# A two-layer hybrid block on one core: half of the second layer's gated merge is placed between the steps of the recurrence and of attention

## The edit

Half of layer 1's merge is moved ahead: 16 of its 32 chunks. The unit order of that layer becomes 4 to 7, then 0 to 3, so that pooling and convolution come first. Chunks 0 to 7 go into the eight steps of the recurrence, chunks 8 to 15 into the eight pairs of attention. Each is cut in two parts, four gate matmuls and then four gate and two branch matmuls, which stand around the state matmuls, the transposes or the weighted values. Gate and branch share a PSUM bank: bank 7 for chunks 0 to 7, banks 0 and 1 in turn for the rest. Their gate is (1 + tanh(x/2)) / 2, with the bias halved once at the start. Layer 1's accumulator lies in the latent slot, whose layout is packed for it, so the slot is free for expert weights only after the output projection. The accumulator of both layers is no longer cleared; the first half of the chunks is written in place of added. Layer 0's merge keeps its place.

```diff
+MERGE = (tuple(range(8)), (4, 5, 6, 7, 0, 1, 2, 3))
+EARLY_MERGE = (0, 4)
...
-            given[held[LATENT]] = given[n - U_EXP + U_GATE]
+            given[held[LATENT]] = given[n - U_EXP + (U_OUT + 1 if EARLY_MERGE[n // UNITS] else U_GATE)]
...
-        accT = A[:, 0:4096].rearrange("p (k t) -> p k t", k=KD)
+        accT = (A[:, 0:4096].rearrange("p (k t) -> p k t", k=KD), lat[:, 4096:6144].rearrange("p (k t) -> p k t", k=KD))
...
+        def early_bank(chunk):
+
+            return 7 if chunk < 8 else chunk % 2
...
                     sp.wait_ge(*aav_p.at(m[1], N_ATT[m[1]]))
+                    if EARLY_MERGE[m[1]]:
+                        sp.wait_ge(*o_p.at(m[1], 2 * TOUT[m[1]]))
...
                         if layer == 0:
                             later_modulation(e - 1, 0, 4)
+                        else:
+                            early_merge(layer, 2 * s + d, 0)
                         pe.wait_ge(*p_ok.at(layer, e))
...
+                        if not emits(layer, s):
+                            early_merge(layer, 2 * s + d, 0)
                         pe.wait_ge(*kw_ok.at(layer, st))
...
                         last.then_inc(st_p.sem, 1)
+                        if not emits(layer, s):
+                            early_merge(layer, 2 * s + d, 1)
...
+                    if layer == 1:
+                        early_merge(layer, 8 + n, 0)
                     pe.wait_ge(*at_ok.at(layer, n + 1))
...
                     last.then_inc(aav_p.sem, 1)
+                    if layer == 1:
+                        early_merge(layer, 8 + n, 1)
...
+            def early_merge(layer, chunk, part):
+
+                pos, c = chunk // 4, chunk % 4
+                n, wg, wb = gate_weights(layer, pos)
+                size = TOUT[layer] * P
+                b = bank[early_bank(chunk)]
+                if part == 0:
+                    if c == 0:
+                        w_need(n)
+                    if chunk >= 1 and chunk != 8:
+                        pe.wait_ge(*mprod_ok.at(layer, chunk if chunk < 8 else max(chunk - 1, 8)))
+                    for k in range(4):
+                        mm(b[:, 0:size], wg[:, k, c * P:(c + 1) * P], hT[:, k, 0:size], start=(k == 0), stop=False)
+                else:
+                    for k in range(4, KD):
+                        last = mm(b[:, 0:size], wg[:, k, c * P:(c + 1) * P], hT[:, k, 0:size],
+                                  start=False, stop=(k == KD - 1))
+                    last.then_inc(mgate_p.sem, 1)
+                    for k in range(2):
+                        last = mm(b[:, size:2 * size], wb[:, k, c * P:(c + 1) * P],
+                                  Y[:, MERGE[layer][pos] // 2 * 2 + k, 0:size], start=(k == 0), stop=(k == 1))
+                    last.then_inc(mbr_p.sem, 1)
...
-                pe.wait_ge(*macc_ok.at(layer, 1))
...
+                    if layer == 1 and n >= 1:
+                        early_product(layer, n - 1)
                     if emits(layer, s):
...
+                if layer == 1:
+                    early_product(layer, 7)
                 dve.wait_ge(*hrt_ok.at(layer, 1))
...
                         turned(n - 1)
+                    if layer == 1 and n >= 2:
+                        early_product(layer, 8 + n - 2)
...
+            def early_product(layer, n):
+
+                size = TOUT[layer] * P
+                k = MERGE[layer][n // 4] % 2 * 4 + n % 4
+                sg, acc = sg_m[:, n % 2, 0:size], accT[layer][:, k, 0:size]
+                dve.wait_ge(*mgate_a.at(layer, n + 1))
+                told(v.scalar_tensor_tensor(out=sg, in0=sg, scalar=1.0, in1=bank[early_bank(n)][:, size:2 * size],
+                                            op0=ALU.add, op1=ALU.mult), mprod_ok, layer, n + 1)
+                if n < 8:
+                    told(v.tensor_scalar(acc, sg, 0.5, None, ALU.mult), macc_ok, layer, n + 1)
+                else:
+                    told(v.scalar_tensor_tensor(out=acc, in0=sg, scalar=0.5, in1=acc, op0=ALU.mult, op1=ALU.add),
+                         macc_ok, layer, n + 1)
...
-                told(v.memset(accT, 0.0), macc_ok, layer, 1)
-                for n in range(32):
+                for n in range(4 * EARLY_MERGE[layer], 32):
...
+            def early_gate(layer, n):
+
+                size = TOUT[layer] * P
+                act.wait_ge(*mbr_p.at(layer, n + 1))
+                if n >= 2:
+                    act.wait_ge(*macc_ok.at(layer, n - 1))
+                fn(sg_m[:, n % 2, 0:size], bank[early_bank(n)][:, 0:size], ACT.Tanh, bias=gate_bias(layer, n), scale=0.5
+                   ).then_inc(mgate_a.sem, 1)
```

More of the change, by code:

```diff
@@ L111, in unit_order, with rest @@
     later = [layer * UNITS + U_MOD + u for layer, u in LATER_MOD]
-    return (of(0, U_MOD, EARLY_MOD) + of(0, U_IN, 4) + later + of(0, U_GATE, UNITS - U_GATE)
-            + of(1, U_IN, UNITS - U_IN))
+    def rest(layer):
+        return [layer * UNITS + U_GATE + j for j in MERGE[layer]] + of(layer, U_OUT, UNITS - U_OUT)
+    return of(0, U_MOD, EARLY_MOD) + of(0, U_IN, 4) + later + rest(0) + of(1, U_IN, 4) + rest(1)
 def ring_places():
@@ L544, in _ @@
                         load_modulation(*at)
-                for u in range(8):
+                for u in MERGE[layer]:
                     n = base + U_GATE + u
@@ L906, in merge @@
             def merge(layer):
-                base = layer * UNITS + U_GATE
                 size = TOUT[layer] * P
+                first = EARLY_MERGE[layer]
                 pe.wait_ge(*yat_ok.at(layer, TOUT[layer]))
                 pe.wait_ge(*conv_ok.at(layer, 1))
-                pe.wait_ge(*macc_ok.at(layer, 1))
-                for j in range(8):
-                    n = base + j
+                for pos in range(first, 8):
+                    n, wg, wb = gate_weights(layer, pos)
                     w_need(n)
-                    wg = w_slot(n)[:, 0:4096].rearrange("p (k c) -> p k c", k=KD)
-                    wb = w_slot(n)[:, 4096:5120].rearrange("p (k c) -> p k c", k=2)
@@ L924, in merge @@
                         for k in range(2):
-                            last = mm(bank[2 + c % 2][:, 0:size], wb[:, k, c * P:(c + 1) * P], Y[:, j // 2 * 2 + k, 0:size],
-                                      start=(k == 0), stop=(k == 1))
+                            last = mm(bank[2 + c % 2][:, 0:size], wb[:, k, c * P:(c + 1) * P],
+                                      Y[:, MERGE[layer][pos] // 2 * 2 + k, 0:size], start=(k == 0), stop=(k == 1))
                         last.then_inc(mbr_p.sem, 1)
@@ L950, in output_projection @@
                         for k in range(KD):
-                            last = mm(bank[e % 2][:, :], accT[:, k, t * P:(t + 1) * P], w[:, k, :],
+                            last = mm(bank[e % 2][:, :], accT[layer][:, k, t * P:(t + 1) * P], w[:, k, :],
                                       start=(k == 0), stop=(k == KD - 1))
@@ L1907, in mlstm @@
                 weights_of(*todo[0])
+                if layer == 1:
+                    for n in range(4):
+                        early_gate(layer, n)
                 for e in range(len(todo)):
@@ L1916, in mlstm @@
                         later_modulation(e)
+                    else:
+                        early_gate(layer, 4 + e)
                 tiles = TOUT[layer]
@@ L1967, in attention @@
                         later_modulation(7 + n // 3)
+                    if layer == 1 and n >= 1:
+                        early_gate(layer, 8 + n - 1)
                     if h == 0 and t >= 1:
                         turn_out(layer, t - 1)
+                if layer == 1:
+                    early_gate(layer, 8 + len(pairs) - 1)
                 turn_out(layer, tiles - 1)
@@ L1975, in turn_out, with gate_bias @@
                    ).then_inc(yat_ok.sem, 1)
+            def gate_bias(layer, n):
+                at = R_BGATE + MERGE[layer][n // 4] * 4 + n % 4
+                return par[:, layer, at:at + 1]
+            def early_gate(layer, n):
[5 more added lines that the diff above has]
+                   ).then_inc(mgate_a.sem, 1)
             def merge(layer):
                 size = TOUT[layer] * P
[L1979 removed]
+                for n in range(4 * EARLY_MERGE[layer], 32):
                     act.wait_ge(*mgate_p.at(layer, n + 1))
[L1981 to L1983 removed]
+                    if n >= 2:
+                        act.wait_ge(*macc_ok.at(layer, n - 1))
+                    fn(sg_m[:, n % 2, 0:size], bank[n % 2][:, 0:size], ACT.Sigmoid, bias=gate_bias(layer, n)
                        ).then_inc(mgate_a.sem, 1)
```

49 lines of the change are left out of this document (30 added, 19 removed).

## The program it belongs to

```python
def gated_merge(h, ys, w_gate, b_gate, w_branch, w_out):
    acc = None
    for i, y in enumerate(ys):
        term = jax.nn.sigmoid(h @ w_gate[i] + b_gate[i]) * (y @ w_branch[i])
        acc = term if acc is None else acc + term
    return acc @ w_out
```

## The kernel as it stood

| | |
|---|---|
| median of three runs | 2598.36 us (2594.55 to 2603.24) |
| profiled execution | 2599.09 us, span 2597.3 us |
| granted TensorE clock, mean | 0.899 |
| TensorE matmul busy | 2145.9 us (83%) |
| VectorE, ScalarE, GpSimd busy | 655.2, 361.6, 383.9 us |
| chain that ended last | TensorE 58%, DMA 29%, VectorE 8% |
| in it, line L921 (gate matmuls) | 13% |
| in it, expert weights | 24% |

### Its profile

The page is one execution under the profiler, slowest core; times in us unless marked ns, Lnnn a source line. Parts: engine busy times, 40 slices in busy tenths (PEclk is TensorE's granted clock), DMA queues, the critical chain, the costliest instruction groups (busy, mean ns, idle before and its releaser), DMA issues.

```text
span 2597.3 us, 27604 instructions
## 1 busy us (share of the span) xinstructions
PE 2145.9 (83%) x10759; PEld 1221.7 (47%) x10759; DVE 655.2 (25%) x1512; ACT 361.6 (14%) x877; POOL 383.9 (15%) x319
## 2 busy tenths in 40 slices
PE   3998789999888898788888839778996888888884
PEld 1444444444344444444444417457854544444442
DVE  2165442111234211111111135532124111111111
ACT  1111120000100111111111102121111111111110
POOL 0000000000004122222222200000002232232231
PEclk8999889999888899899999969858997999898997
DMA  8123852222213499999999742202453799999995
GB/s 313 49 84 110 308 211 81 81 81 69 97 49 116 171 360 370 365 353 359 357 352 379 285 159 90 81 1 81 142 193 132 292 392 383 377 386 382 375 381 175
DMA packets 198062, 585.91 MB, mean 226 GB/s; under 512 B 29019, under 2 KB 36009, under 8 KB 197549
## 3 DMA queue, kind: packets, MB, share of 16 engines
q1 hardware_dynamic: 162720, 531.92, 53.3%
q0 software_dynamic: 32480, 41.99, 6.7%
q10 hardware_dynamic: 2732, 10.23, 1.0%
HBM read 577.39 MB, written 46.04 MB: 240 GB/s over the span
## 4 chain that ended last, share of the span: by engine, by line
PE 58%; DMA 29%; DVE 8%; issue 2%; SPq 2%; ACT 1%; POOL 0%; POOLq 0%; DVEq 0%; ACTq 0%
DMA ring<-in_moe_w 24%; PE bank L921 13%; PE bank L689 8%; PE bank L1037 7%; PE bank L1032 5%; PE bank L951 3%; PE bank L925 3%; PE bank L1060 3%; DMA f_rows<-A 2%; PE bank L619 2%; PE bank L1055 2%; PE bank L1024 2%; DMA ring<-in_w_mod 1%; PE bank L998 1%; SPq L511 1%
## 5 line engine op out<-in xcount | busy, mean ns | idle before, releaser
L1037 PE MATMUL bank<-ring,B 128*64 128x256 f32 x3488 | 464.2, 426 | 156.1 <-DMA ring<-in_moe_w 155.2
L1037 PEld LDWEIGHTS bank<-ring,B 128*64 128x64 f32 x3488 | 270.9, 153 | 325.2 <-DMA ring<-in_moe_w 175.2
L921 PE MATMUL bank<-hT,ring 128*128 128x512 f32 (+1 forms) x1024 | 345.1, 490 | 9.2 <-DVE A L1562 9.2
L2119 POOL DMA_INDIRECT f_rows<-A x128 | 203.1, 1587 | 815.7 <-DMA f_rows<-A 494.1
L921 PEld LDWEIGHTS bank<-hT,ring 128*128 128x128 f32 x1024 | 196.5, 192 | 147.1 <-issue 133.5
L1706 DVE TENSOR_TENSOR B<-bank,B 128x128 f32<-128x128 f32 (+1 forms) x128 | 39.8, 311 | 794.5 <-ACT B L2019 794.5
L689 PE MATMUL bank<-hT,ring 128*128 128x512 f32 (+1 forms) x608 | 223.5, 521 | 2.3 <-DVE hT L1215 2.3
L1060 PE MATMUL bank<-ring,B 128*64 128x256 f32 x1744 | 212.2, 385 | 1.0 <-ACT B L2027 1.0
L2149 POOL DMA_DIRECT2D h_rows<-B x6 | 3.2, 541 | 1242.7 <-ACT B L2011 1242.7
L1032 PE MATMUL bank<-ring,B 128*128 128x512 f32 x304 | 145.1, 633 | 25.1 <-DMA ring<-in_moe_w 24.0
L689 PEld LDWEIGHTS bank<-hT,ring 128*128 128x128 f32 x608 | 115.7, 192 | 104.5 <-issue 96.5
(11 more groups left out here) (294 smaller groups left out, 1810.9 us busy)
## 6 DMA issues: line engine op xcount, KB each, us to landing
ring<-in_moe_w SPq DMA_DIRECT2D x384, 1024.0 KB
ring<-in_w_mod SPq DMA_DIRECT2D x16, 3072.0 KB
ring<-in_w_gate SPq DMA_DIRECT2D x16, 2048.0 KB
ring<-in_w_in SPq DMA_DIRECT2D x4, 3072.0 KB
ring<-in_w_branch SPq DMA_DIRECT2D x16, 512.0 KB
ring<-in_w_out SPq DMA_DIRECT2D x4, 2048.0 KB
ring<-in_moe_ws SPq DMA_DIRECT2D x6, 1024.0 KB
ring<-in_w_in SPq DMA_DIRECT2D x2, 2752.0 KB
```

The source lines that it names most:

```text
L921: last = mm(bank[c % 2][:, 0:size], wg[:, k, c * P:(c + 1) * P], hT[:, k, 0:size], start=(k == 0), stop=(k == KD - 1))
L1037: last = mm(bank[2][64 * j:64 * j + 64, 0:256].rearrange("p (i f) -> p i f", i=2), xT[:, at:at + 64], w13[:, :, k, j * P:(j + 1) * P], sta ...
L2119: pool.indirect_dma_start(out=rows_of(f_rows[acc], layer, form), out_offset=bass.IndirectOffsetOnAxis(ap=rows, axis=0), in_=ysb[:, slot, 0 ...
```

## Timing with the edit

The edit saved 1.6% of the run time.

The changed kernel took 2556.6 us, the median of four runs (2551.78 to 2560.09), beside 2599.63 for the kernel before (four runs). The ratio is 0.9835, with an interval of 0.9811 to 0.9858: faster by about 43 us. The profiled execution took 2556.61 us, with a span of 2554.8 against 2597.3.

A forecast was written before the change was run, and what follows sets the result against it. TensorE was taken to bound layer 1, with holes at half clock before the merge and a weight stream held by TensorE. Terms -74.7 - 7.0 + 24.2 + 11.0 + 1 = -45.5 gave 2553 us, range 2540 to 2574.

The forecast's parts named there:

- Merge: Layer 1's merge: sixteen chunks leave (69.1 us), clearing's idle time 4.1 and a cold first product's 1.5 go; -74.7 us.
- Layer 0: Layer 0's merge without the clearing: 4.1 us of idle time and 2.9 of cold first gate product saved; -7.0 us.
- State steps: Four state-only recurrence steps with chunks: 22.7 us against 9.5, TensorE idling 1.0 us a step for VectorE's product; +13.2.
- Output steps: Four output-giving recurrence steps with chunks, at full clock: 35.3 us against 29.2; +6.1.
- the low clock: Output steps of the recurrence: extra loss from clock drops in holes, 4 us taken as middle of bounds 0 and 8.
- Recurrence's end: VectorE's last product and accumulation lie between the sum of squares and the reciprocal: +0.9 us at most.
- rival 5: Recurrence without half-clock and a warm start into attention: 2546 us; chance 0.15.
- Attention: Eight head pairs with a chunk each at full clock, 6.72 us a pair: 57.7 us against 46.7; +11.0.
- Stores and loads: 3 MB more of loads in flight beside the normalized rows' store that GpSimd's scatter waits for: +1 us.
- rival 4: The normalized rows' store is caught behind the weight loads: +9 us instead of +1, 2561 us; chance 0.12.
- rival 3: Second layer's end hangs on weight transfers from the merge on, leaving only layer 0's 7 us: 2592; chance 0.05.
- Rivals 1 and 2: Recurrence alone stays at low clock, about 2589, chance 0.07; recurrence and attention both do, about 2641, chance 0.03.

The follow-up runs named there:

- e2: Changed kernel with only chunks 0 to 7 moved, into the recurrence, the other 24 in the merge: 2581.25 us, ratio 0.9939 to the kernel before.
- e5: On top of e4, chunks 0 to 3 use two PSUM banks in turn instead of one: 2547.71 us in one execution.
- e4: Changed kernel with VectorE's chunk product put before the wait for the weighted values in the four output steps: 2543.91 us, ratio 0.9791 to the kernel before.
- e7: On top of e5, all of chunk 0 before the first state matmul, chunk 7 behind the last weighted values: 2533.18 us, ratio 0.9755 to the kernel before.

## Looking back

### Why the prediction came out

The predicted 2553 us stand against 2556.6 measured, -45.5 against -43. By its steps, from the two profiled executions:

- **Merge, -74.7.** Measured -70.5 to the first expert and -4.0 of idle time, -74.5. Sixteen chunks at 4.32 are 69.1, and the warm start (3.72 for 5.12) is the rest. The term is right in its parts. e2 shows what the warm start needs: with the recurrence alone filled the first product is cold again, 5.51.
- **Layer 0, -7.0.** Measured -4.2 at the merge's start, -5.5 at the output projection, -3.7 by the recurrence. The step that failed is "there the clock was full ... and only about 0.5 us of gap is left": two gaps stand together, 0.73 for VectorE around the output transposes and 0.47 for ScalarE's copy, and the first product took 8.65, not 7.03. All eight kernels without the clearing have 8.64 to 8.66 there. The text had it in its range (2.9 "of it stays"); 1.6 stayed. That a part is given back later, 1.2 us of it by the second norm, was not foreseen.
- **State steps, 22.7.** Measured 24.2: a first step of 5.8 for 5.3, and three of 6.13 for 5.8. The mechanism was right (a wait of 1.10 for VectorE's product, 1.0 predicted; e5 takes it away and gets 3.2 us). The matmuls took 5.03 and not 4.8.
- **Output steps, 35.3 and 4 for the low clock.** The steps at full clock are right: 9.74 for the first against 9.7, and 5.83 (1696.71 to 1702.54, where nothing is cold) is what 5.8 stood for. The term that was too small is the low clock: 41.8 - 35.3 = 6.5 us, of which 3.0 are in the last step alone (8.87 for 5.83). That lies inside the bounds of 0 and 8, but the 4 was their middle and not worked out, so how near it came is luck. The price of one loss was read from the 3.59 of the earlier trace rows; in the same trace the same group, behind the same wait of 2.34 us, took 1.90 at 271.98, so a hole of one length cost 1.7 us in one step and nothing in another. The prediction took these holes as given; e4 shows that they come from the place of one 0.42 us product in VectorE's queue, and that 9 us hang on it.
- **Recurrence's end, +0.9 at most.** Measured +0.3. The first scores of attention took 3.78 us as before, so the warm start of rival 5 did not come.
- **Attention, +11.0.** Measured +9.5: pairs of 6.51 for 6.72, because the 0.18 us wait of the earlier trace rows is filled too.
- **Stores and loads, +1.** The scatter's wait is 8.78 for 8.62, and between 8.66 and 9.02 in the runs with more loads queued. The loads were still running when the store landed: the DMA share in the 16 us behind it is 0.51, where the earlier trace rows have 0.04. So the store is not behind the loads, and rival 4 falls. This agrees with the Trainium skill (DMA: Bandwidth & Descriptors, Queues, rings and completion order), by which each DMA engine takes turns between the queues that have work for it.
- **The weight stream** (rival 3): from expert 0 to the end all nine kernels take 580 to 582 us, whether that stretch begins at 1957.36 (e7) or at 2014.98 (before). So the whole stream moves with the merge's end, as the earlier trace rows had it.
- **Rivals 1 and 2**: no stage stayed cold. The clock falls in the holes of the output steps and returns within each, at a mean of 0.84 and not 0.50, and the loss is about 6 us, not the 35 that rival 1 adds; e4, whose holes are 0.4 to 1.1 us, loses nothing. The Trainium skill (TensorE: Matmul & The Clock Gate, HAM oscillation) tells of a loop that starts every turn cold; its waits are 3 to 5 us, and those here, of 1.2 to 2.0 us, show the same direction and not the extent.

The misses upwards, the low clock (+2.5) and layer 0 (+3.3) and the state steps (+1.5), were partly met by attention (-1.5), the experts (-1.3), the store (-0.8) and the recurrence's end (-0.6). That the total is nearer than its terms is luck in part.

### What to carry to other kernels

Work moved under a wait costs what its new place gets longer, so price each place by itself: the same 4.32 us chunk netted 3.1 us in attention and 0.9 in the recurrence. Then look at the hand-over that releases the filler's own buffer. One short operation behind a longer chain in VectorE's queue made the hole, the clock dropped in the hole, and moving the operation ahead of a wait took 9.0 us off the stage and the ratio from 0.9835 to 0.9791. Filler that keeps TensorE busy can also halve the time of the old work beside it, where that ran at the low clock: an attention pair's scores took 2.02 us before and 1.02 with the chunk beside them.

### What was not expected of the hardware

The length of the gap just ahead does not give the loss of clock behind it. In e4's output steps gaps of 0.57 and 0.39 us, and one of 1.07, left the clock at 1.00, and so did the gaps of 1.10 in the change's state steps (the next eight records took 2.00 us). At layer 0's merge, gaps of 0.52, 0.73 and 0.47 us within 3 us, behind a busy stretch, made the next product 8.65 us for 7.03. In the last step of the recurrence a gap of 1.23 was followed by a product of 3.78 us for 1.97, and the one of 1.98 two steps earlier by a milder 3.06. And behind the wait of 3.25 us in layer 1's input projection the clock stayed full in five of the nine profiles and fell in four. What decides it was not isolated.

ScalarE's tanh among exponentials brought no table load, and a table load, where one stands (ahead of the merge's sigmoids), took 1.28 us.
